# One software pipeline over all attention units of a sparse-attention decoder layer

## The diff under test

The items of all 32 units go into one list `G`, and one loop issues scores and exponentials two items ahead of the value products, across unit borders too. What stood between units is hung on items: `cmp_scores`, `cmp_pv` and `cmp_chain` of the next unit come before the loop's step for a unit's first item, `o_transpose` of the unit before comes after item 3 and `selb_transpose` of the next unit after item 8 (counted from 0). The score bank and the `pT` buffer of an item are taken when it is issued, so that `o_transpose` and `cmp_scores` take their banks in the same rotation.

```diff
             cmp_pv(0)
             cmp_chain(0)
             selb_transpose(0)
-            deferred = []
+            G = []
             for u in range(32):
-                g, qt = divmod(u, 8)
-                if u + 1 < 32:
-                    if (u + 1) % 8 == 0:
-                        cmp_scores((u + 1) // 8)
-                    cmp_pv(u + 1)
-                    cmp_chain(u + 1)
                 its = []
                 for br in (1, 2):
                     items, fin = branch_items(u, br)
                     for k, it in enumerate(items):
-                        its.append((it, fin if k == len(items) - 1 else None))
-                slots = []
-                for i, (it, fin) in enumerate(its):
-                    slots.append((sbank[0] % 2, pbuf[0] % 3))
-                    sbank[0] += 1
-                    pbuf[0] += 1
-                for j in range(min(2, len(its))):
-                    its[j][0][0](slots[j][0])
-                    its[j][0][1](slots[j][0], slots[j][1])
-                for i, (it, fin) in enumerate(its):
-                    if i + 2 < len(its):
-                        its[i + 2][0][0](slots[i + 2][0])
-                        its[i + 2][0][1](slots[i + 2][0], slots[i + 2][1])
-                    it[2](slots[i][1])
-                    if fin is not None:
-                        fin()
-                    if i == 3 and deferred:
-                        deferred.pop()()
-                if deferred:
-                    deferred.pop()()
-                deferred.append(lambda u=u: o_transpose(u))
+                        its.append([it[0], it[1], it[2], [fin] if k == len(items) - 1 else []])
+                pre = []
                 if u + 1 < 32:
-                    selb_transpose(u + 1)
-            while deferred:
-                deferred.pop()()
+                    if (u + 1) % 8 == 0:
+                        pre.append(lambda u=u: cmp_scores((u + 1) // 8))
+                    pre.append(lambda u=u: cmp_pv(u + 1))
+                    pre.append(lambda u=u: cmp_chain(u + 1))
+                its[0].append(pre)
+                if u >= 1:
+                    its[3][3].append(lambda u=u: o_transpose(u - 1))
+                if u + 1 < 32:
+                    its[min(8, len(its) - 3)][3].append(lambda u=u: selb_transpose(u + 1))
+                G.extend(its)
+            G[-1][3].append(lambda: o_transpose(31))
+            slots = []
+            n = len(G)
+
+            def issue(j):
+                slots.append((sbank[0] % 2, pbuf[0] % 3))
+                sbank[0] += 1
+                pbuf[0] += 1
+                G[j][0](slots[j][0])
+                G[j][1](slots[j][0], slots[j][1])
+            issue(0)
+            issue(1)
+            for i in range(n):
+                if len(G[i]) > 4:
+                    for f in G[i][4]:
+                        f()
+                if i + 2 < n:
+                    issue(i + 2)
+                G[i][2](slots[i][1])
+                for f in G[i][3]:
+                    f()
 
         jobs.append((None, 0, attention))
         jobs.append((None, 0, lambda s: pg.barrier()))
```

## What the kernel has to compute

```python
o_cmp, p_cmp = compressed_attention(q, kcb, vcb)     # over 127 compressed blocks
idx = select_blocks(p_cmp, S)                        # top 8 blocks of 64 keys
o_sel = selected_attention(q, ks, vs, idx)
o_win = window_attention(q, kw, vw)                  # the last 512 keys
o_attn = gb[:, :, 0]*o_cmp + gb[:, :, 1]*o_sel + gb[:, :, 2]*o_win
```

## Baseline

| what | value |
|---|---|
| time, median of 3 runs | 2427.3 us |
| the profiled execution, time and span | 2424.58 us, 2422.9 us |
| TensorE busy | 2158.2 us (89%) |
| ScalarE busy | 670.3 us (28%) |
| VectorE busy | 590.9 us (24%) |
| attention, 680 to 1240 us: TensorE busy | 462.42 us |
| attention: ScalarE busy | 416.25 us |
| attention: VectorE busy | 226.19 us |
| attention: granted TensorE clock | 0.99 |
| attention: 560 exponentials (L622), mean | 687 ns |
| attention: 120 value products of the compressed branch | 18.2 us |

### One profiled run, no edit

How to read it: one execution, slowest core, us unless ns; L and a number is a source line. 1 busy time by engine, 2 the same in 40 slices (tenths; PEclk the granted TensorE clock), 3 DMA queues, 4 the chain that set the end, 5 groups by cost and what they waited for, 6 DMA issues and landing times.

```text
span 2422.9 us, 34331 instructions; the slowest of 8 cores (2414.3 to 2422.9 us)
## 1 busy us (share of the span) xinstructions
PE 2158.2 (89%) x13092; PEld 1190.9 (49%) x13200; DVE 590.9 (24%) x1651; ACT 670.3 (28%) x1043; POOL 189.3 (8%) x217
## 2 busy tenths in 40 slices
PE   2599999998978888888889999999999999999593
PEld 1345454793444444444444555555544444444483
DVE  4600000120044343434311233332221111111124
ACT  3311101001267777777742111111111110000003
POOL 0000000001100000000001111111111111111010
PEclk9986869999989999999999999999999999999797
DMA  9322222426500000000026656556556556565754
GB/s 214 134 35 35 36 35 35 53 22 87 70 1 1 1 1 1 1 1 1 1 36 79 78 70 84 74 72 85 70 70 85 72 75 82 70 82 75 191 75 152
DMA packets 224176, 148.21 MB, mean 61 GB/s; under 512 B 6160, under 2 KB 219408, under 8 KB 219792
## 3 DMA queue, kind: packets, MB, share of 16 engines
q0 software_dynamic: 218832, 110.30, 36.1%
q1 hardware_dynamic: 5184, 35.70, 4.1%
HBM read 247.89 MB, written 8.39 MB: 106 GB/s over the span
## 4 chain that ended last, share of the span: by engine, by line
PE 83%; ACT 6%; DMA 5%; issue 4%; DVE 1%; ACTq 0%; SPq 0%; POOL 0%; DVEq 0%; POOLq 0%
PE psum L326 83%; ACT sb_pT L622 3%; DMA sb_R<-xctx 3%; DMA sb_pan<-w_o 2%; ACT sb_hnT L669 1%; ACT sb_KV L873 1%; ACT sb_R L352 1%; DVE sb_R L360 0%; ACT sb_expT L520 0%; DMA sb_pan<-w_in 0%; ACT sb_selbT L589 0%; ACTq L149 0%; DVE sb_hnT L897 0%; DVE sb_hnT L881 0%; PE psum L371 0%
## 5 line engine op out<-in xcount | busy, mean ns | idle before, releaser
L326 PE MATMUL psum<-sb_hnT,sb_pan 128*128 128x512 bf16 (+1 forms) x5983 | 1208.8, 362 | 17.1 <-DMA sb_pan<-w_in 7.9
L326 PEld LDWEIGHTS psum<-sb_hnT,sb_pan 128*128 128x128 bf16 x6080 | 589.9, 97 | 633.4 <-issue 24.4
L622 ACT ACTIVATE sb_pT<-psum,sb_cA 128x512 bf16<-128x512 f32 x560 | 375.4, 687 | 100.4 <-PE psum L326 97.9
L326 PE MATMUL psum<-sb_R,sb_KV 128*128 128x512 bf16 x560 | 212.4, 379 | 54.4 <-ACT sb_pT L622 18.9
L326 PEld LDWEIGHTS psum<-sb_KV,sb_pT 128*128 128x128 bf16 x2240 | 168.1, 97 | 128.8 <-issue 21.9
L326 PE MATMUL psum<-sb_KV,sb_pT 128*128 128x129 bf16 x2240 | 215.1, 220 | 15.6 <-ACT sb_pT L622 15.6
L301 POOL DMA_DIRECT2D sb_pan<-w_in x77 | 67.6, 878 | 1638.4 <-PE psum L326 1027.6
L326 PE MATMUL psum<-sb_selbT,sb_cB 128*128 128x512 bf16 x400 | 152.3, 381 | 0.3 <-ACT sb_selbT L589 0.3
L832 ACT ACTIVATE sb_KV<-psum,sb_cA 128x512 f32<-128x512 f32 x64 | 44.0, 687 | 366.4 <-PE psum L326 366.4
L326 PE MATMUL psum<-sb_pan,sb_KV 128*128 128x256 bf16 x1024 | 115.0, 277 | 28.0 <-DMA sb_pan<-w_o 26.0
L844 DVE TENSOR_TENSOR sb_KV<-psum,sb_KV 128x512 f32<-128x512 f32 x64 | 44.3, 692 | 374.4 <-PE psum L326 374.4
(11 more groups left out here) (105 smaller groups left out, 1171.2 us busy)
## 6 DMA issues: line engine op xcount, KB each, us to landing
sb_pan<-w_in POOLq DMA_DIRECT2D x152, 512.0 KB, 7.3
sb_R<-xctx SPq DMA_DIRECT2D x16, 1024.0 KB, 5.7
sb_pan<-p_attn POOLq DMA_DIRECT2D x16, 512.0 KB, 6.7
sb_pan<-p_conv POOLq DMA_DIRECT2D x16, 512.0 KB, 6.7
sb_pan<-w_o POOLq DMA_DIRECT2D x16, 512.0 KB, 7.5
sb_hnT<-xctx SPq DMA_DIRECT2D x8, 1024.0 KB, 21.2
out<-sb_hnT SPq DMA_DIRECT2D x8, 1024.0 KB, 3.9
sb_pan<-w1k POOLq DMA_DIRECT2D x4, 512.0 KB, 8.7
```

Source lines behind the costliest of these rows:

```text
L326: op("pe", lambda e: e.matmul(out, lhsT=lhsT, rhs=rhs, start=start, stop=stop, skip_group_check=True), reads=reads, writes=writes)
L622: op("act", lambda e: e.activation(out=pT[p][:], in_=psb[b][:, 0:512], func=AF.Exp, bias=cA[:, CA_KV + kt:CA_KV + kt + 1], scale=SCALE), r ...
```

## On the chip

Change in run time: -2.8%.

| what | before | after |
|---|---|---|
| time, median | 2425.89 us (8 runs) | 2356.63 us (8 runs) |
| ratio, 95% interval | 1 | 0.9716 (0.9705 to 0.9727) |
| profiled execution, time and span | 2424.58 us, 2422.9 us | 2357.81 us, 2356.0 us |
| TensorE busy, whole kernel | 2158.2 us (89%) | 2156.4 us (92%) |
| ScalarE busy, whole kernel | 670.3 us | 671.2 us |

In some executions of any of these kernels the cores of one die show a lower granted clock (0.83 in place of 0.96, for instance) and the time is longer; the ratios leave these executions out and the medians do not, and the run with the bank rotation alone has one single time that counts.

What follows compares the result with a forecast made beforehand. The ring through attention's two score banks was taken to set the pace, with neither TensorE nor ScalarE full. Savings of 57 + 15 - 18 = 54 us out of 2427.3 us gave 2373 us, 8 times in 10 between 2356 and 2390.

Steps and rivals of the forecast that it cites:

- the output transpose: Attention, once a unit: taking its bank in the rotation cuts 1.66 us between exponentials to about 1.0; counted 0.5 us, 31 times: 15 us.
- what is given back: Attention stream: selection copy amid it, up to 0.28 us, and compressed value products delaying a score tile about 0.3 us: 18 us.
- The two score banks set the pace: Attention: scores, exponential, scores again into the freed bank set the pace; two selected-branch items take 1.58 us, 0.79 us each.
- the window branch runs at about ScalarE's own 0.69 us: Attention's window branch: fewer score matmuls, so it runs nearly at ScalarE's 0.69 us an item.
- About 1.8 us of each border's 1.92 us goes: Attention, unit ends: issuing the next unit's two score tiles before the last value products saves about 1.8 us, 31 times: 57 us.
- VectorE's selection chain ends about 1 us before the transpose needs it: Selection transpose behind item 8: chain ends 6.9 us after a point that item 8 follows by about 8 us; margin 1 us.
- The forecast way to slower: Were the chain 2.5 us behind, the selection transpose would stall each unit: gain lost, about 2440 us; chance of slower 0.03.

## Review

### Why the prediction was nearly right, and where it fell short

Forecast were 2373 us (2356 to 2390) and a gain of 54 us; measured were 2356.63 us and a gain of 69.3 us, 0.6 us inside the range's lower end. The direction and the mechanisms held. Two terms were mis-sized, both towards too small a gain: the output transpose (15 us forecast, 22.7 measured) and what is given back (18 us forecast, about 8 measured). With these two put right, the forecast's own sum is 57 + 23 - 8 = 72 us, against 70.6 us by which the stage became shorter.

The main cause of the outcome is idle time that was taken out of attention at 31 unit borders and 31 output transposes. Attention is a ring over two PSUM banks: TensorE puts scores into a bank, ScalarE takes the exponential, and TensorE puts scores into the freed bank again; at these places ScalarE had stood idle. From the first to the last exponential the stage took 484.2 us in place of 554.8, with TensorE busy 458 us in both. The gain splits in halves. With the change's lookahead alone taken away the kernel took 2390.6 us, so the lookahead is worth 34 us. The rest, 36.6 us of the stretch, is not lookahead at all: moving the selection transpose from the unit's end into the stream saved 13.9 us when done alone, and taking the score bank at issue, so that the output transpose stands in the bank rotation, saved 22.7 us when done alone.

Step by step:

- "The two score banks set the pace, 0.79 us an item of the selected branch, and the change leaves that": supported. After the change five such exponentials still take 3.84 us, 0.79 us from one to the next. (That the window branch runs at about ScalarE's own 0.69 us does not stand in the rows that the prediction names for it; the trace has it, five exponentials in 3.41 us at a unit's end.) On "Consistent bubbles" the Trainium skill says, in Perfetto Trace Analysis, section Optimization Strategy, that a gap that repeats for a stretch can mean too little SBUF or PSUM for the next tile. The trace agrees as far as it goes: a gap of 0.23 us returned every 1.58 us before, and its releaser was TensorE's scores. No run here gave the ring a third bank.
- "About 1.8 us of each border's 1.92 us goes, 57 us": held. After the change the last exponential of one unit and the first of the next ran within 1.39 us, back to back, so the whole 1.92 us went there. (1.8 by 31 is 56, a small slip in the forecast.) What the forecast left out is that three of the 31 borders are not like this: there eight exponentials of the compressed branch stand between the units, before and after, and two units around such a border gained 3.9 to 4.1 us together in place of 4.6. The two errors work against each other, so that this term came out near 57 us is in part luck. The experiments showed that it has two parts: without the lookahead, with the selection transpose moved, 1.40 us of the 1.92 us stayed.
- "The output transpose in rotation saves 0.5 us a unit, 15 us": too small. The rotation alone saved 22.7 us, 0.73 us a unit, and taking it out of the finished change cost 21.5 us of the stretch. The prediction read the stall in one unit as 1.66 us from exponential to exponential, set 1.0 us for it in rotation (it is 0.88 us), and then took a smaller average because it thought that other units lose less. The failed step is this averaging. Outside the rotation the transpose's bank goes by the parity of the number of items, so units of two kinds alternate, and the parity only decides whether ScalarE waits before the copy (0.83 us) or after it (0.89 us). With the transpose taken out of the rotation again, up to the last six exponentials of the unit one kind lost 0.77 us and the other 0.65.
- "Given back: 0.28 us for the selection copy and 0.3 us for the compressed value products, 18 us": too large. The first exponential pair behind the products came 1.82 us after the one before in place of 1.58 us, about 0.25 us by 31 = 8 us; that half held. The copy cost about 0.01 us a unit: with bank rotation alone six exponentials behind the output transpose took 5.65 us, and with the copy moved in among them 5.66 us. Done twice in the kernel after, it cost 5 to 6 us in all (6.5 us of the stretch), so one copy just fits into the slack and a second one does not. The failed step was to charge ScalarE's time in full although the same prediction had said that ScalarE is not what sets the pace. The Trainium skill states in ScalarE: Activation LUTs, section What ACT_TABLE_LOAD costs, that ACTIVATEs back to back overlap by about 93 ns. The trace agrees: the exponential behind the 0.27 us copy started 0.20 us after the copy did, an overlap of 0.07 us, and two exponentials overlap by 0.10 us; so the copy takes less of ScalarE's time than its duration says.
- "VectorE's selection chain ends about 1 us before the transpose needs it": held, with 0.8 us at the border looked at and 0.45 us in the tightest. The forecast way to slower, that the transpose waits there, did not occur, but the place behind item 8 is only just late enough.

With the measured sizes the sum nearly closes, as an estimate: border 1.9 us, output transpose 0.73 us, products -0.25 us, copy about 0, together 2.4 us by 31 = 74 us, against 70.6 us seen. Of the 3 us between them about 2 lie at the three borders with the compressed branch's exponentials. The rest is that an ordinary unit became 2.32 us shorter and not 2.4, which was not traced further. The lookahead was not run without the moved selection transpose; with that in place it is worth 34 us with the bank rotation and 35 us (540.9 - 505.7) without it.

### What to carry to other kernels

When a stage is a ring over two buffers, look for everything that breaks its rotation, not only for the place where it drains: a helper that took one of the two banks outside their rotation cost 22 us here, beside the 34 us that lookahead over 31 borders was worth, and mending it alone, without any lookahead, gave about the same. Before you multiply one border by their number, see whether all borders look alike: three of 31 did not here. Charge work that moves into a stream against the slack of the engine that takes it, first against the gap that the ring leaves, and only what does not fit against the time. And before the next unit's work is put behind a fixed item, read how long its producer's chain takes: here 6.9 us against a place 7.7 us behind the same start.

### What the runs showed of the hardware

Two ScalarE instructions in a row start closer together than the first one lasts: the 128x128 copy took 0.27 us and the exponential behind it started after 0.20 us, and two exponentials of 0.687 us each took 1.27 us from first start to last end where both scores were ready, an overlap of 0.10 us. Two copies with the same target did not overlap: 0.64 us for twice 0.27 us. TensorE busier in attention (458 of 485 us in place of 458 of 554) kept its granted clock of 1.00.
